# Input projections of an attention stage from split parts, and modulation sums moved from VectorE to GpSimd and ScalarE

### Which function is being tuned?

```python
cs = jax.nn.silu(c)
for layer in range(DEPTH):
    mod = cs @ ada_w[layer] + ada_b[layer]                    # 1024 -> 6 * 1024
    sh1, sc1, gt1, sh2, sc2, gt2 = jnp.split(mod[:, None, :], 6, axis=-1)
    h = rms_norm(x, norm_g[layer, 0]) * (1.0 + sc1) + sh1
    y = hybrid_attention(h, ...) if layer % 2 == 0 else rwkv7_bidir(h, ...)
    x = x + gt1 * y
    h = rms_norm(x, norm_g[layer, 1]) * (1.0 + sc2) + sh2
    x = x + gt2 * peer(h, ...)

def hybrid_attention(h, w_in, ...):
    qa, ka, va, qb, kb, vb = jnp.split(h @ w_in, IN_SPLITS, axis=-1)   # (512, 1024) @ (1024, 2304)
    # q and k: rms_norm per head of 64, qb and kb rotated; softmax attention; output projection
```

### What does the change do?

Projection outputs 1 to 17 are made from split parts, three fp32r matmuls for each contraction of 128; output 0 stays as it was. ScalarE writes the high parts of the weights (two buffers) and of the activations; GpSimd writes the weights' low parts and VectorE the activations' low parts, each in place of the full-precision tile. The 16 late modulation tiles leave VectorE: 11 of them are scaled by ScalarE and added by GpSimd beside the projections, 5 are multiplied and added by GpSimd beside the attention units. The order of these tiles changes, and some buffers share memory in a new way.

```diff
         self.x = self.sb(ctx, "x", [P, DC, T])
+        with ExitStack() as same_place:
+            self.h_rest = self.sb(same_place, "h_rest", [P, DC, T + 2], F32R)
         self.h = self.sb(ctx, "h", [P, DC, T + 2])
...
         qkv = K.sb(ctx, "at_qkv", [P, QKV_CHUNKS, T])
+        with ExitStack() as projecting:
+            wh = K.sb(projecting, "at_wh", [P, 2, DC, P], F32R)
         vtok = K.sb(ctx, "at_vtok", [P, TC, 4, P])
...
+        with ExitStack() as early:
+            bucket = K.sb(early, "at_bucket", [REL_BUCKETS, REL_W])
+            relrow = K.sb(early, "at_relrow", [MAPS, REL_W])
...
+        with ExitStack() as in_units:
+            prob = K.sb(in_units, "at_prob", [P, 2, 2, T])
+            probT = K.sb(in_units, "at_probT", [P, 2, 2, TC, P])
...
-            relrow = K.sb(early, "at_relrow", [MAPS, REL_W])
+        ada_ring = K.sb(ctx, "at_ada_ring", [P, 2, LATE_TILE])
+        with ExitStack() as projecting:
+            hh = K.sb(projecting, "at_hh", [P, DC, T], F32R)
         heads = K.sb(ctx, "at_heads", [P, DC, T])
...
-        ADA_TILES = [(k, part) for k in range(DC) for part in range(2)]
+        ADA_TILES = [(k, part) for part in range(2) for k in range(DC)]
+        ADA_BESIDE = [i for i in range(2, QKV_CHUNKS) if i % 3]
+
+        def load_ada(gp, i):
+            k, part = ADA_TILES[i]
+            if i >= 2:
+                gp.wait_ge(ada_accumulated, i - 1)
+            gp.dma_start(ada_ring[:, i % 2, :], io["ada_w"][k * P:(k + 1) * P, EARLY + part * LATE_TILE:EARLY + (part + 1) * LATE_TILE]
+                         ).then_inc(ada_loaded[i % 2], 16)
+
+        def add_ada(gp, i):
+            k, part = ADA_TILES[i]
+            half = ada_acc[:, part * LATE_TILE:(part + 1) * LATE_TILE]
+            if i >= len(ADA_BESIDE):
+                gp.wait_ge(ada_loaded[i % 2], 16 * (i // 2 + 1))
+                nc.gpsimd.tensor_tensor(ada_ring[:, i % 2, :], ada_ring[:, i % 2, :],
+                                        K.cs[:, k:k + 1].to_broadcast([P, LATE_TILE]), ALU.mult).then_inc(ada_scaled, 1)
+            gp.wait_ge(ada_scaled, i + 1)
+            if k == 0:
+                nc.gpsimd.tensor_copy(half, ada_ring[:, i % 2, :]).then_inc(ada_accumulated, 1)
+            else:
+                gp.wait_ge(ada_accumulated, i)
+                nc.gpsimd.tensor_tensor(half, half, ada_ring[:, i % 2, :], ALU.add).then_inc(ada_accumulated, 1)
+            if i + 2 < len(ADA_TILES):
+                load_ada(gp, i + 2)
+
+        def w_rest(m):
+
+            return wt_rest[:, m % WR]
+
+        def h_rest(c):
+
+            return K.h_rest[:, c, 1:T + 1]
...
             @block.gpsimd
             def _(gp):
-                for i, (k, part) in enumerate(ADA_TILES):
-                    if i >= 2:
-                        gp.wait_ge(ada_accumulated, i - 1)
-                    gp.dma_start(ada_ring[:, i % 2, :], io["ada_w"][k * P:(k + 1) * P, EARLY + part * LATE_TILE:EARLY + (part + 1) * LATE_TILE]
-                                 ).then_inc(ada_loaded[i % 2], 16)
+                for i in range(2):
+                    load_ada(gp, i)
+                for m in range(1, QKV_CHUNKS):
+                    gp.wait_ge(w_high, m)
+                    nc.gpsimd.tensor_tensor(w_rest(m), wt[:, m % WR], wh[:, m % 2].bitcast(F32),
+                                            ALU.subtract).then_inc(w_low, 1)
+                    if m in ADA_BESIDE:
+                        add_ada(gp, ADA_BESIDE.index(m))
...
                 for m in range(QKV_CHUNKS):
-                    pe.wait_ge(w_loaded[m % WR], 16 * (m // WR + 1))
+                    if m == 0:
+                        pe.wait_ge(w_loaded[0], 16)
+                    else:
...
                     for k in range(DC):
                         if m == 0:
                             pe.wait_ge(shifted, k + 1)
-                        last = nc.tensor.matmul(K.ps[m % 3][:, :], wt[:, m % WR, k, :], K.hc(k), start=(k == 0),
-                                                stop=(k == DC - 1))
+                            last = nc.tensor.matmul(K.ps[0][:, :], wt[:, 0, k, :], K.hc(k), start=(k == 0),
+                                                    stop=(k == DC - 1))
+                            if k < DC - 1:
+                                last.then_inc(h_used, 1)
+                        else:
+                            if m == 1:
+                                pe.wait_ge(h_low, k + 1)
+                            last = split_matmul(nc, K.ps[m % 3][:, :], (wh[:, m % 2, k, :], w_rest(m)[:, k, :]),
+                                                (hh[:, k, :], h_rest(k)), k == 0, k == DC - 1)
                     last.then_inc(projected, 1)
...
+                def weights_high(m):
+                    act.wait_ge(w_loaded[m % WR], 16 * (m // WR + 1))
+                    if m >= 3:
+                        act.wait_ge(projected, m - 1)
+                    nc.scalar.activation(wh[:, m % 2], wt[:, m % WR], ACT.Copy).then_inc(w_high, 1)
+
+                def scale_ada(i):
+                    k, part = ADA_TILES[i]
+                    act.wait_ge(ada_loaded[i % 2], 16 * (i // 2 + 1))
+                    nc.scalar.activation(ada_ring[:, i % 2, :], ada_ring[:, i % 2, :], ACT.Identity,
+                                         scale=K.cs[:, k:k + 1]).then_inc(ada_scaled, 1)
+
+                weights_high(1)
                 shift_rows(K, act, 0, 0, scaled, shifted)
+                for c in range(DC):
+                    act.wait_ge(shifted, c + 1)
+                    nc.scalar.activation(hh[:, c, :], K.hc(c), ACT.Copy).then_inc(h_high, 1)
+                    if c == DC // 2 - 1:
+                        weights_high(2)
                 for m in range(QKV_CHUNKS):
                     act.wait_ge(projected, m + 1)
+                    if 1 <= m < QKV_CHUNKS - 2:
+                        weights_high(m + 2)
...
+                    if m + 2 in ADA_BESIDE:
+                        scale_ada(ADA_BESIDE.index(m + 2))
...
                     scale_rows(K, 0, 0, c, scaled)
+                for c in range(DC):
+                    dve.wait_ge(h_high, c + 1)
+                    if c < DC - 1:
+                        dve.wait_ge(h_used, c + 1)
+                    else:
+                        dve.wait_ge(projected, 1)
+                    nc.vector.tensor_tensor(h_rest(c), K.hc(c), hh[:, c, :].bitcast(F32), ALU.subtract).then_inc(h_low, 1)
...
-                def add_ada(i):
-                    k, part = ADA_TILES[i]
-                    half = ada_acc[:, part * LATE_TILE:(part + 1) * LATE_TILE]
-                    dve.wait_ge(ada_loaded[i % 2], 16 * (i // 2 + 1))
-                    if k == 0:
-                        nc.vector.tensor_scalar(half, ada_ring[:, i % 2, :], K.cs[:, k:k + 1], None,
-                                                ALU.mult).then_inc(ada_accumulated, 1)
-                    else:
-                        dve.wait_ge(ada_accumulated, i - 1)
-                        nc.vector.scalar_tensor_tensor(out=half, in0=ada_ring[:, i % 2, :], scalar=K.cs[:, k:k + 1],
-                                                       in1=half, op0=ALU.mult, op1=ALU.add).then_inc(ada_accumulated, 1)
-
                 for m in range(QK_CHUNKS):
-                    if m >= 1:
-                        add_ada(m - 1)
                     dve.wait_ge(std_done, m + 1)
...
-                for i in range(QK_CHUNKS - 1, len(ADA_TILES)):
-                    add_ada(i)
...
+            @block.gpsimd
+            def _(gp):
+                for i in range(len(ADA_BESIDE), len(ADA_TILES)):
+                    add_ada(gp, i)
+                gp.wait_ge(ada_accumulated, len(ADA_TILES))
...
+            with ExitStack() as same_place:
+                wt_rest = K.sb(same_place, "at_wt_rest", [P, 4, DC, P], F32R)
             wt = K.sb(opening, "at_wt", [P, 4, DC, P])
             w_loaded = [K.sem(f"at_w_loaded{i}") for i in range(4)]
             stage_modulation(K, wt, w_loaded)
-            attention_out = stage_attention(K, wt, w_loaded)
```

More of the change, by code:

```diff
@@ L354, in in_tiles, with stage_attention @@
     return m.rearrange("p (t f) -> p t f", f=P)
-def stage_attention(K, wt, w_loaded):
+def stage_attention(K, wt, wt_rest, w_loaded):
     nc, io = K.nc, K.io
@@ L382, in stage_attention @@
         ada_acc = K.sb(ctx, "at_ada_acc", [P, 6 * D - EARLY])
-        with ExitStack() as early:
-            ada_ring = K.sb(early, "at_ada_ring", [P, 2, LATE_TILE])
-            bucket = K.sb(early, "at_bucket", [REL_BUCKETS, REL_W])
-            relrow = K.sb(early, "at_relrow", [MAPS, REL_W])
+        ada_ring = K.sb(ctx, "at_ada_ring", [P, 2, LATE_TILE])
+        with ExitStack() as projecting:
+            hh = K.sb(projecting, "at_hh", [P, DC, T], F32R)
         heads = K.sb(ctx, "at_heads", [P, DC, T])
-        prob = K.sb(ctx, "at_prob", [P, 2, 2, T])
-        probT = K.sb(ctx, "at_probT", [P, 2, 2, TC, P])
         nmax = K.sb(ctx, "at_nmax", [P, 2, 2])
```

(14 more changed lines are left out.)

### What does the profiler show before the change?

The page is one execution under the profiler, slowest core; times in us unless marked ns, Lnnn a source line. Parts: engine busy times, 40 slices in busy tenths (PEclk is TensorE's granted clock), DMA queues, the critical chain, the costliest instruction groups (busy, mean ns, idle before and its releaser), DMA issues. The chain is left out here.

```text
span 4316.1 us, 60204 instructions
## 1 busy us (share of the span) xinstructions
PE 4176.3 (97%) x22324; PEld 3395.4 (79%) x22324; DVE 2368.6 (55%) x4017; ACT 1443.5 (33%) x1976; POOL 452.9 (10%) x388
## 2 busy tenths in 40 slices
PE   6989999999999999998989998999999999999999
PEld 2456888888888888885779998788888888888887
DVE  6775884555234555556366674587555423444444
ACT  2252333333222222224434443333333322222222
POOL 0001340000000000001432221334000000000000
PEclk9999999999999999998999999999999999999999
DMA  6401345655656666654522212234566665565554
GB/s 269 142 21 69 100 141 184 207 196 194 214 178 234 222 239 217 238 181 164 180 69 61 63 44 59 91 108 146 183 209 208 208 193 176 182 201 181 201 184 141
DMA packets 320459, 700.98 MB, mean 162 GB/s; under 512 B 80120, under 2 KB 146168, under 8 KB 312352
## 3 DMA queue, kind: packets, MB, share of 16 engines
q1 hardware_dynamic: 318000, 682.14, 46.9%
q0 software_dynamic: 2304, 16.78, 1.1%
HBM read 538.39 MB, written 161.00 MB: 162 GB/s over the span
## 5 line engine op out<-in xcount | busy, mean ns | idle before, releaser
L1426 DVE TENSOR_TENSOR pe_lo<-pe_raw,pe_hi 128x2048 fp32r<-128x2048 f32 x222 | 508.9, 2292 | 1267.1 <-ACT pe_hi L1192 1267.1
L860 PE MATMUL bank<-pe_hh,pe_hi 128*128 128x512 f32 x2304 | 913.5, 397 | 13.4 <-DVE pe_hl L1340 9.3
L862 PE MATMUL bank<-pe_hh,pe_lo 128*128 128x512 f32 x2304 | 899.6, 390 | 0.0
L861 PE MATMUL bank<-pe_hl,pe_hi 128*128 128x512 f32 x2304 | 899.6, 390 | 0.0
L860 PE MATMUL bank<-pe_ah,pe_hi 128*128 128x512 f32 x2048 | 796.7, 389 | 0.0
L861 PE MATMUL bank<-pe_al,pe_hi 128*128 128x512 f32 x2048 | 796.7, 389 | 0.0
L862 PE MATMUL bank<-pe_ah,pe_lo 128*128 128x512 f32 x2048 | 796.7, 389 | 0.0
L1192 ACT ACTIVATE pe_hi<-pe_raw 128x2048 fp32r<-128x2048 f32 x272 | 520.4, 1913 | 580.5 <-PE bank L862 579.9
L860 PEld LDWEIGHTS bank<-pe_hh,pe_hi 128*128 128x128 f32 x2304 | 433.8, 188 | 101.4 <-DVE pe_hl L1340 10.6
L862 PEld LDWEIGHTS bank<-pe_hh,pe_lo 128*128 128x128 f32 x2304 | 433.6, 188 | 91.5
L861 PEld LDWEIGHTS bank<-pe_hl,pe_hi 128*128 128x128 f32 x2304 | 434.2, 188 | 85.7
(11 more groups left out here) (318 smaller groups left out, 4914.3 us busy)
## 6 DMA issues: line engine op xcount, KB each, us to landing
pe_raw<-in_stream SPq DMA_DIRECT2D x272, 1024.0 KB, 5.7
acts<-h SPq DMA_DIRECT2D x128, 512.0 KB, 7.7
gates<-pe_shared SPq DMA_DIRECT2D x32, 2048.0 KB, 7.4
pe_w<-gates SPq DMA_DIRECT2D x32, 2048.0 KB, 10.1
h<-acts SPq DMA_DIRECT2D x128, 512.0 KB, 4.1
ada_ring<-in_ada_w SPq DMA_DIRECT2D x32, 768.0 KB, 6.6
at_ada_ring<-in_ada_w POOLq DMA_DIRECT2D x16, 1024.0 KB, 7.3
rwkv_proj<-rp_out SPq DMA_DIRECT2D x64, 256.0 KB, 2.2
```

Source lines behind the costliest of these rows:

```text
L860: nc.tensor.matmul(out, left[0], right[0], start=start, stop=False)
L861: nc.tensor.matmul(out, left[0], right[1], start=False, stop=False)
L862: return nc.tensor.matmul(out, left[1], right[0], start=False, stop=stop)
L1426: nc.vector.tensor_tensor(lo[:, side], raw[:, side], hi[:, side].bitcast(F32), ALU.subtract).then_inc(low, 1)
```

### How long did it take before?

| | |
|---|---|
| time, median of 3 | 4318.43 us (4317.84 to 4321.69) |
| profiled execution, its own time | 4318.03 us |
| its span | 4316.1 us |
| TensorE busy | 4176.3 us (97%) |
| VectorE busy | 2368.6 us (55%) |
| ScalarE busy | 1443.5 us (33%) |
| GpSimd busy | 452.9 us (10%) |
| mean granted TensorE clock | 0.987 |

### What was expected?

TensorE was taken to set the pace in the projections. From 4318.4 us, 24 us saved and 4 us added (2 for stalls, 2 for slower VectorE in the attention units) gave about 4298.5 us, range 4290 to 4309.

### Did it help?

The kernel needs nearly the same time, 0.37% more.

The changed kernel takes 4337.92 us (median; 4333.72 to 4340.93) against 4319.86 us of the kernel before on the same chip: ratio 1.0037, 95% interval 1.0027 to 1.0046. It is 18 us slower, where 20 us faster had been forecast.

The account below looks back on a forecast made before the run.

Parts of the forecast that it names:

- 24 less 2: Projection outputs 1 to 17: 24 us saved by split parts, less 2 us allowed for stalls from GpSimd.
- The step that the five late modulation tiles on GpSimd fit the attention units and slow VectorE by 2 us: Attention units: five late tiles, about 10 us each on GpSimd, fit there but may slow VectorE, 2 us allowed.
- The step that three matmuls on split parts save 24 us on 17 outputs, all on the path: Projections: split-part contractions take 5.44 us against 6.98 us, 1.42 us less per output after small losses, 24 us in all.
- The step that GpSimd's 18.1 us for three outputs fit into TensorE's 19.3 us, with 2 us of stalls: Projections: GpSimd's low weights and two modulation tiles per three outputs stay just under TensorE's time; 2 us of stalls allowed.
- The sign of being wrong, that GpSimd runs a third slower beside VectorE: Projections: three outputs then cost GpSimd 24 us, losing 27 us; time near 4328 us; slower had chance 0.04.
- the rate term: Projections: TensorE's matmul rates make each of 17 outputs 1.42 us shorter, 24 us together.

### Why was the prediction wrong?

**Main cause.** The change put GpSimd's arithmetic beside VectorE's, and in these runs a VectorE instruction that reads two tensors from SBUF and meets a GpSimd sum, difference or product stands still until that has ended: one of 0.16 us took 4.45 us. In the 32 attention units, where VectorE is on the path, this cost 28 us (118.4 us before, 146.5 us after). Cutting only GpSimd's work in the units to 8 of 2048 columns brought the units to 117.8 us and the time to 4306.3 us; leaving that work whole and giving VectorE one operand in PSUM, the banks that matmuls write, brought them to 122.5 us and 4308.5 us (kernel before on that chip: 4316.4 us). Beside the projections it took away much of the gain from the split: cutting the sums there too gave 11.5 us back, and leaving them whole with one VectorE operand in PSUM gave 7.2 us back.

Forecast and measurement lie 38 us apart, 20 us faster against 18 us slower. By the profiled executions the units make 26 us of that, and projection outputs 1 to 17 make 14 us (8 us won where 24 less 2 were forecast); small differences elsewhere take 2 us off.

**The step that the five late modulation tiles on GpSimd fit the attention units and slow VectorE by 2 us sank the forecast.** It cost 28 us. The tiles did fit the time, but a unit is a chain through VectorE: in the first four units the product with lambda, 0.16 us by itself, took 2.0 to 4.5 us, and the final sum 4.6 to 4.9 us in place of 0.75 us. From one such product to the next these four units took 9.5 to 13.1 us, 43.9 us together, where the fifth and later ones took 3.7 us each. The added lengths of product, scaling and final sum come to 29 us over the four units, the whole loss. TensorE's granted clock was lower in the first 70 us of the units, 0.76 against 0.91 before, but it is not needed to explain the loss.

**The step that three matmuls on split parts save 24 us on 17 outputs, all on the path, was right in mechanism, a quarter too large undisturbed, three times too large in the changed kernel.** Outputs 1 to 17 fell from 132.4 to 124.5 us, 8 us. With GpSimd's modulation sums cut to 8 columns they fell to 113.0 us, 19.4 us. The 24 us came from TensorE's rates alone. Of the 11.5 us between 124.5 and 113.0, 8.6 us are time that the rotation waited in TensorE's queue for VectorE: 10.3 us in the changed kernel, 1.7 us with the sums cut.

**The step that GpSimd's 18.1 us for three outputs fit into TensorE's 19.3 us, with 2 us of stalls, was right about GpSimd, and asked the wrong question.** GpSimd's additions took 4.64 us, its low weights 2.40 us, and TensorE's matmuls waited 0.3 us for the low weights. The sum set each engine against TensorE's pace by itself. It left out that VectorE waits for GpSimd where it reads both its operands from SBUF. With VectorE's normalising product and rotary sum reading one operand from PSUM, and GpSimd's work unchanged, the outputs took 117.3 us.

**The sign of being wrong, that GpSimd runs a third slower beside VectorE, named the right side for another reason.** GpSimd kept its pace within 0.4 us an instruction, and VectorE gave way. That the time went up does not bear it out.

**What the trace before could have told.** GpSimd ran no arithmetic in this stage of the kernel before, but it did at the output projection, beside an addition on VectorE that reads two tensors from SBUF. The timeline of the kernel before there:

```profile
341.81 9.46 POOL L1296 TENSOR_TENSOR pe_lo<-pe_raw,pe_hi 128x2048 fp32r<-128x2048 f32 x2 [158.89 <-ACT pe_hi L1192]
...
345.98 0.91 DVE L308 TENSOR_TENSOR h<-h 128x512 f32<-128x512 f32 x1
...
349.41 2.41 DVE L308 TENSOR_TENSOR h<-h 128x512 f32<-128x512 f32 x1
...
356.28 0.68 DVE L308 TENSOR_TENSOR h<-h 128x512 f32<-128x512 f32 x1
```

The addition takes 0.68 us alone, 0.91 us when it gets in between GpSimd's two instructions, and 2.41 us when it starts inside the second; it then ends at 351.82 us, half a microsecond after GpSimd does (351.27 us). Such a row gives a price for the change: a VectorE instruction with two tensors from SBUF may cost what is left of a GpSimd instruction of 4.7 us. The Trainium skill, page "SBUF — State Buffer", sections "SBUF: two separate sides" and "Who interferes with whom", states this as a rule: the port pair that VectorE and GpSimd share is an exclusive lock for a whole instruction, taken by a VectorE instruction with two SBUF inputs (against a GpSimd instruction that reads SBUF) or in a two-port mode, and the one that comes second is blocked in full. The traces agree on the operands and on the length of the wait: 4.45 us for 0.16 us, 4.63 us for 0.75 us, 3.90 us for a TENSOR_SCALAR of 0.48 us, and no change for instructions with an operand in PSUM (0.685 us) or for the reciprocal, with one tensor from SBUF (3.34 us). On the order they agree only in part: by their records the final sums of the first three units began 0.45 to 0.47 us ahead of GpSimd's multiplication, during the issue of a load, and waited it out all the same. No run shows what decides there.

**What is left of the 24 us, and what stays open.** The 24 us rest on 1.42 us for each output: eight full-precision products at 6.98 us less 24 on split parts at 5.44 us, which is 1.54 us (1.53 us was written), less a margin. Undisturbed, the pace from one mean of squares to the next was (140.99 - 71.39) / 9 = 7.73 us before, and (126.09 - 61.63) / 10 = 6.45 us with GpSimd's modulation sums cut to 8 columns:

```profile
71.39 1.02 PE L463 MATMUL bank<-at_sq,consts 128*128 128x512 f32 x2
...
140.99 1.02 PE L463 MATMUL bank<-at_sq,consts 128*128 128x512 f32 x2
```

```profile
61.63 1.02 PE L513 MATMUL bank<-at_sq,consts 128*128 128x512 f32 x2
...
126.09 1.02 PE L513 MATMUL bank<-at_sq,consts 128*128 128x512 f32 x2
```

That is 1.29 us for each output, about 22 us on 17 (an estimate from these paces): the rate term was some 2 us too large. Of the 2.5 us between 22 and the 19.4 us measured, the rotation's wait takes 1.7 us. The last microsecond was not taken apart.

### What carries over to other kernels?

Work given to GpSimd is not free for VectorE: before moving it, list VectorE's instructions in the same stretch that read two tensors from SBUF, or scale from SBUF to SBUF, and add what is left of a GpSimd instruction to each that is on the path. Look in the trace for the same VectorE instruction at two lengths: the longer one ends with a GpSimd instruction, or about half a microsecond behind it. Where both must run, leave one of VectorE's operands in PSUM, which here gave back 24 of 28 us in the units with GpSimd's work whole, or keep GpSimd's work where VectorE has slack.

### What did the runs show of the hardware that was not expected?

A small VectorE instruction waits as long as a large one: one element per partition took 4.45 us. A copy of 128x13 from SBUF to SBUF, 0.15 us in the kernel before, took 0.97 us in the changed kernel and ended with a copy on GpSimd (64.89 and 64.87 us). The wait is counted as busy time, so VectorE looked busier (2412.0 us against 2368.6 us) although 16 modulation sums had left it.

A waiting VectorE instruction does not always get in between two GpSimd instructions that follow each other at once. In the changed kernel the cosine product waited through both of these, 5.98 us:

```profile
171.40 2.41 POOL L476 TENSOR_TENSOR at_wt_rest<-at_wt,at_wh 128x1024 fp32r<-128x1024 f32 x1
...
172.96 5.98 DVE L641 TENSOR_TENSOR at_rtmp<-at_qkv,consts 128x512 f32<-128x512 f32 x1
173.76 4.62 POOL L457 TENSOR_TENSOR at_ada_acc<-at_ada_acc,at_ada_ring 128x2048 f32<-128x2048 f32 x1
```

Another such product, at 164.77 us, got in between two of them and took 1.29 us, and GpSimd's second one then took 5.02 us in place of 4.6 us.

GpSimd can be the one that waits. In the run with GpSimd's work in the units cut to 8 of 2048 columns, a multiplication of 0.19 us that began 0.08 us behind a final sum took 0.73 us:

```profile
200.97 0.75 DVE L817 SCALAR_TENSOR_TENSOR at_prob<-at_prob,at_rlam 128x512 f32<-128x512 f32 x1
201.05 0.73 POOL L452 TENSOR_TENSOR at_ada_ring<-at_ada_ring,cs 128x8 f32<-128x8 f32 x1 [2.03 <-DMA at_ada_ring<-in_ada_w]
```
